# Joining the phases of an eight-core RG-LRU and gated-DeltaNet layer, and one conversion moved to GpSimd

### What does this kernel compute?

```python
def hybrid_layer(x, ...):
    u = rms_norm(x, norm_pre)
    z = u @ w_in                       # 8208 columns
    lru_x, lru_gate, gdn_qkv, gdn_gate, gdn_b, gdn_a, m_lru, m_gdn = split(z)

    lru_xc = causal_depthwise_conv(lru_x, lru_conv_buf, lru_conv_w) + lru_conv_b   # width 4
    # rg_lru, 8 blocks of 128 channels; x32 is lru_xc in float32
    r  = sigmoid(x32_block @ wa + ba)
    ig = sigmoid(x32_block @ wx + bx)
    log_a = 8 * r * log_sigmoid(a_logit)
    a = where(reset, 0, exp(log_a))
    b = where(reset, 1, sqrt(-expm1(2 * log_a))) * ig * x32
    h[t] = a[t] * h[t-1] + b[t]
    lru_out = h * silu(lru_gate)

    q, k, v = split(silu(causal_depthwise_conv(gdn_qkv, gdn_conv_buf, gdn_conv_w)))
    beta = sigmoid(gdn_b)
    g = -exp(A_log) * softplus(gdn_a + dt_bias)
    o, S = gated_delta_rule_chunked(l2norm(q), l2norm(k), v, g, beta, S0)
    gdn_out = rms_norm(o) * silu(gdn_gate)

    merged = sigmoid(m_lru) * (lru_out @ w_br_lru) + sigmoid(m_gdn) * (gdn_out @ w_br_gdn)
    return x + rms_norm(merged @ w_out, norm_post), new_states
```

### What does the change do?

The input phase no longer has a block: its engine programs are handed to the DeltaNet phase, which runs them first. What came at its end (beta and g, their sums, the split into bf16 rows, the transposes of rows and of the loaded states) becomes tasks in `gdn_order`. The diagonals are built in the input program, the weights are loaded after given x tiles, and the states after the x tiles. RG-LRU and output share one block; the first 16 products of the output phase get an order of their own, in which products of `xn` and `gdn_out` come ahead of those of `lru_out`, and each of the four kinds of product has its own semaphore. In the RG-LRU, `xf` is now made by ScalarE from PSUM and `xh` by GpSimd from `xf`. The SBUF allocations of the joined phases are put in another order.

```diff
@@ gdn_order
+    for t, task in ((-0.9, "zs"), (-0.8, "beta"), (-0.2, "soft"), (0.4, "g"), (4.9, "cum"), (5.2, "gexp"), (5.4, "split")):
+        put(t, task, 0)
+    for i in range(6):
+        put(9.3 + 0.8 * i, "rtr", 0, i)
+        put(9.4 + 0.8 * i, "rcp", 0, i)
+    for b in range(5):
+        put(16.0 + 2.1 * b, "stt", 0, b)
+        put(16.6 + 2.1 * b, "stc", 0, b)
@@ lru_order
-        put(t1 + 3.0, "xh", g, s)
-        put(t1 + 3.7, "xf", g, s)
+        put(t1 + 3.0, "xf", g, s)
+        put(t1 + 3.7, "xh", g, s)
@@ phase_a, sync
-                    elif i == 7:
-                        st_in.up(e.dma_start(out=st_c[:, 0:D], in_=self.slc), 16)
...
+            q.wait_ge(x16s, NT - 2)
+            st_in.up(e.dma_start(out=st_c[:, D:D + 3072], in_=self.sgc), 16)
...
@@ phase_a, gpsimd
-                for j in (1, 0, 2, 3):
-                    for hh in range(2):
-                        self.load_w(e, hh, j, self.winr[16 + 8 * j + hh])
                 q.wait_ge(blks, 1)
...
+            q.wait_ge(vecs_in, 16)
+            diags(e)
+            for n, j in ((8, 1), (NT - 3, 0), (NT - 1, 2), (NT, 3)):
+                q.wait_ge(x16s, n)
+                for hh in range(2):
+                    self.load_w(e, hh, j, self.winr[16 + 8 * j + hh])
@@ phase_gdn, tensor
+                first["pe"](e, q)
                 for task in order:
                     nm, k = task[0], task[1]
-                    if nm == "proj":
+                    if nm in ("cum", "rtr", "stt"):
+                        first[nm](e, q, *task[2:])
+                    elif nm == "proj":
...
                     elif nm == "tr":
+                        q.wait_ge(first["stc"], 5)
@@ phase_lru, gpsimd
+                elif nm == "xh":
+                    i, n = slot(g, s), ntok(s)
+                    q.wait_ge(*done("xf", g, s))
+                    q.wait_ge(S["ri"], i - 1)
+                    S[nm].up(e.tensor_copy(out=xh[i % 2][:, 0:n], in_=xf[i % 2][:, 0:n]))
@@ phase_lru, scalar
-                    elif nm == "xh":
-                        i, n = slot(g, s), ntok(s)
-                        q.wait_ge(*done("cv", g, s))
-                        q.wait_ge(S["ri"], i - 1)
-                        S[nm].up(e.activation(out=xh[i % 2][:, 0:n], in_=self.bank(4 + i % 2, 0, n), func=AF.Identity, bias=V[:, V_LCB + g:V_LCB + g + 1]))
+                elif nm == "xf":
+                    i, n = slot(g, s), ntok(s)
+                    q.wait_ge(*done("cv", g, s))
+                    q.wait_ge(S["b1"], i - 1)
+                    q.wait_ge(S["xh"], i - 1)
+                    S[nm].up(e.activation(out=xf[i % 2][:, 0:n], in_=self.bank(4 + i % 2, 0, n), func=AF.Identity, bias=V[:, V_LCB + g:V_LCB + g + 1]))
@@ phase_lru, vector
-                    if nm == "xf":
-                        i, n = slot(g, s), ntok(s)
-                        q.wait_ge(*done("xh", g, s))
-                        q.wait_ge(S["b1"], i - 1)
-                        S[nm].up(e.tensor_scalar(out=xf[i % 2][:, 0:n], in0=self.bank(4 + i % 2, 0, n), scalar1=V[:, V_LCB + g:V_LCB + g + 1], scalar2=None,
-                                                 op0=ALU.add))
@@ phase_out
+        prods = [(0, 0), (0, 1), (1, 0), (1, 1), (0, 3), (1, 3), (2, 0), (2, 1), (3, 0), (3, 1), (0, 2), (1, 2), (2, 3), (2, 2), (3, 3), (3, 2)]
+        prods += [(u, j) for u in range(4, NU) for j in range(4)]
@@ phase_out, tensor
+            for u, j in prods:
...
+                if u >= 2:
+                    q.wait_ge(*((a_t, 2 * (u - 2) + j + 1) if j < 2 else (v_t, 2 * (u - 2) + j - 1)))
+                else:
+                    q.wait_ge(*lru_done(("za", "gm", "xf", "th")[j], 7, 4))
+                if j == 2:
+                    q.wait_ge(*lru_done("ou", 7, 0 if s < 2 else 1))
@@ phase_out, scalar / vector / gpsimd, ahead of their first task
+            q.wait_ge(*lru_done("cv", 7, 4))
+            q.wait_ge(*lru_done("ou", 7, 1))
+            q.wait_ge(*lru_done("ri", 7, 4))
```

More of the change, by code:

```diff
@@ L297, in build @@
             self.persistent()
[L298 to L302, removed]
             with ExitStack() as ph:
-                self.phase_gdn(ph)
+                first = self.phase_a(ph)
+            with ExitStack() as ph:
+                self.phase_gdn(ph, first)
                 self.end_phase()
@@ L307, in build, with lru_and_out, _ @@
             with ExitStack() as ph:
-                self.phase_lru(ph)
-                self.end_phase()
+                lru = self.phase_lru(ph)
             with ExitStack() as ph:
-                self.phase_out(ph)
+                out = self.phase_out(ph, lru[4])
+                self.lru_and_out(lru, out)
                 self.end_phase()
         return nc
+    def lru_and_out(self, lru, out):
+        with self.nc.Block() as block:
+            @block.gpsimd
+            def _(e):
+                q = Eng(e, self.seen["pool"])
+                lru[0](e, q)
+                out[0](e, q)
+            @block.sync
+            def _(e):
+                out[4](e, Eng(e, self.seen["sp"]))
+            @block.tensor
+            def _(e):
+                q = Eng(e, self.seen["pe"])
+                lru[1](e, q)
+                out[1](e, q)
+            @block.scalar
+            def _(e):
+                q = Eng(e, self.seen["act"])
+                lru[2](e, q)
+                out[2](e, q)
+            @block.vector
+            def _(e):
+                q = Eng(e, self.seen["dve"])
+                lru[3](e, q)
+                out[3](e, q)
     def io(self):
@@ new lines, in act @@
+        def act(e, q):
+            for i in range(NT):
+                c = ss[:, i:i + 1]
+                q.wait_ge(xin[i % NB], 16 * (i // NB + 1))
+                q.wait_ge(av, av.n)
+                av.up(e.activation(out=junk[:], in_=xt[i % NB][:], func=AF.Square, accum_out=c))
+                q.wait_ge(av, av.n)
+                av.up(e.activation(out=c, in_=c, func=AF.Ln, scale=1.0 / D, bias=EPS))
+                q.wait_ge(av, av.n)
+                rs.up(e.activation(out=c, in_=c, func=AF.Exp, scale=-0.5))
+                if i == 5:
+                    q.wait_ge(blkp, 1)
+                    blks.up(e.copy(out=blk[:], in_=self.bank(7, 0, 128)))
+                elif i == 8:
+                    q.wait_ge(loaded, 32)
+                    q.wait_ge(vecs_in, 16)
+                    logA.up(e.activation(out=clru[:], in_=self.vecs[:, V_LAL:V_LAL + 8], func=AF.Exp, scale=-1.0))
+                    q.wait_ge(logA, 1)
+                    logA.up(e.activation(out=clru[:], in_=clru[:], func=AF.Ln, bias=1.0))
+                    logA.up(e.activation(out=alog[:], in_=alog[:], func=AF.Exp))
@@ new lines, in a_stc, with dve, evac @@
+        def a_stc(e, q, b):
+            q.wait_ge(stp, b + 1)
+            if b < 4:
+                dst = self.lcT[:] if b == 3 else self.gcT[:, b * 8:b * 8 + 8, 3:51]
+                stc.up(e.copy(out=dst, in_=self.bank(2 + b, 0, 384).rearrange("p (g s) -> p g s", s=48)))
+            else:
+                stc.up(e.mul(out=self.h0T[:], in_=self.bank(7, 128, 256).rearrange("p (g s) -> p g s", s=16), mul=2.0))
+        def dve(e, q):
+            def evac(i):
+                q.wait_ge(xtr, i + 1)
+                q.wait_ge(vecs_in, 16)
+                xns.up(e.tensor_tensor(out=self.xn[:, :, i * 128:(i + 1) * 128],
+                                       in0=self.bank16(i % 2).rearrange("p (k t) -> p k t", t=128),
+                                       in1=self.vecs[:, V_NPRE:V_NPRE + 8].unsqueeze(2).broadcast_to([128, KC, 128]), op=ALU.mult))
+            for i in range(NT):
+                q.wait_ge(rs, i + 1)
+                q.wait_ge(xtr, i - NB + 1)
+                x16s.up(e.tensor_scalar(out=x16[i % NB][:], in0=xt[i % NB][:], scalar1=ss[:, i:i + 1], scalar2=None, op0=ALU.mult))
+                if i > 0:
+                    evac(i - 1)
+            evac(NT - 1)
+            q.wait_ge(logA, 3)
+            consts.up(e.tensor_scalar(out=self.negA[:], in0=alog[:], scalar1=-1.0, scalar2=None, op0=ALU.mult))
@@ new lines, in v_rcp, with pe, zmm @@
+        def v_rcp(e, q, i):
+            a, b = i // 3, i % 3
+            n = min(1024, TT - b * 1024)
+            q.wait_ge(rtr, i + 1)
+            rcp.up(e.tensor_copy(out=gst[a][:, b * 1024:b * 1024 + n], in_=self.bank16((2, 7, 6)[b])[0:48, 0:n]))
+        def pe(e, q):
+            def zmm(i):
+                q.wait_ge(xns, i + 1)
+                for k in range(KC):
+                    ins = e.matmul(self.bank(2, i * 16, i * 16 + 16), lhsT=self.xn[:, k, i * 128:(i + 1) * 128], rhs=wba[:, k, :],
+                                   start=(k == 0), stop=(k == KC - 1))
+                zp.up(ins)
+            q.wait_ge(ident, 1)
+            for i in range(NT):
+                q.wait_ge(x16s, i + 1)
+                q.wait_ge(xns, i - 1)
+                for k in range(KC):
```

(194 more changed lines are left out.)

793 lines of the change are left out of this document (271 added, 522 removed).

### Where does the old version spend its time?

The page is one execution under the profiler, slowest core; times in us unless marked ns, Lnnn a source line. Parts: engine busy times, 40 slices in busy tenths (PEclk is TensorE's granted clock), DMA queues, the critical chain, the costliest instruction groups (busy, mean ns, idle before and its releaser), DMA issues. The chain is left out here.

```text
span 1544.8 us, 29998 instructions; the slowest of 8 cores (1536.7 to 1544.8 us)
## 1 busy us (share of the span) xinstructions
PE 1252.6 (81%) x9102; PEld 775.2 (50%) x9102; DVE 808.7 (52%) x1584; ACT 794.5 (51%) x1770; POOL 587.2 (38%) x884
## 2 busy tenths in 40 slices
PE   2589887888977888877888875788878399999996
PEld 2536556465655565565555564444434144444443
DVE  3615666546666446667356575366776711221236
ACT  3536665645665546657366662277767421111156
POOL 3054445345444525463444352133233222232147
PEclk9999996989998989989899986699989699999999
DMA  9300004021013011022020041110010122331067
GB/s 209 103 13 2 2 2 84 6 56 29 2 20 65 6 55 30 2 37 49 12 77 2 16 69 31 56 28 14 15 28 14 30 39 35 76 55 28 1 222 265
DMA packets 46886, 72.81 MB, mean 47 GB/s; under 512 B 3924, under 2 KB 25660, under 8 KB 46556
## 3 DMA queue, kind: packets, MB, share of 16 engines
q1 hardware_dynamic: 34636, 47.26, 10.0%
q0 software_dynamic: 12096, 23.63, 9.5%
HBM read 75.35 MB, written 19.15 MB: 61 GB/s over the span
## 5 line engine op out<-in xcount | busy, mean ns | idle before, releaser
L947 PE MATMUL ps<-s_xn,s_w 128*128 128x512 bf16 (+1 forms) x1280 | 272.1, 358 | 40.4 <-ACT s_gzb L1261 9.6
L947 PEld LDWEIGHTS ps<-s_xn,s_w 128*128 128x128 bf16 x1280 | 113.4, 101 | 148.1 <-issue 60.3
L1168 DVE TENSOR_TENSOR s_gpy<-ps,s_gpy 128x512 bf16<-128x512 f32 (+1 forms) x200 | 134.0, 676 | 93.4 <-PE ps L1028 92.2
L1788 DVE SCALAR_TENSOR_TENSOR s_mt<-s_ms,ps 128x512 f32<-128x512 f32 (+1 forms) x80 | 48.6, 608 | 190.7 <-PE ps L1723 190.7
L1503 PE MATMUL ps<-s_xn,s_w 128*128 128x512 bf16 (+1 forms) x640 | 141.5, 370 | 3.4 <-PEq L795 3.4
L962 PE MATMUL ps<-s_gzb,s_gdg 128*128 128x512 f32 (+1 forms) x480 | 135.5, 407 | 9.1 <-DVE s_gzb L1132 2.8
L1723 PE MATMUL ps<-s_xn,s_w 128*128 128x512 bf16 (+1 forms) x640 | 127.1, 353 | 16.8 <-PEq L1442 16.8
L1762 ACT ACTIVATE s_ms<-ps 128x512 f32<-128x512 f32 (+1 forms) x80 | 42.7, 534 | 190.3 <-PE ps L1723 190.2
L1671 POOL TENSOR_TENSOR s_merged<-s_mt 128x512 bf16<-128x512 f32 (+1 forms) x40 | 44.2, 1105 | 180.1 <-DVE s_mt L1788 179.2
L1028 PE MATMUL ps<-s_gpy,s_gpt 128*128 128x128 bf16 x784 | 81.8, 230 | 35.0 <-ACT s_gpy L1316 19.9
L867 POOL TENSOR_TENSOR s_gsq<-s_gkq 128x512 bf16<-128x512 bf16 (+1 forms) x80 | 72.9, 911 | 96.7 <-ACT s_gkq L1280 96.6
(11 more groups left out here) (273 smaller groups left out, 2792.3 us busy)
## 6 DMA issues: line engine op xcount, KB each, us to landing
s_w<-winr POOLq DMA_DIRECT2D x64, 256.0 KB, 4.4
s_xt<-xp SPq DMA_DIRECT2D x16, 512.0 KB, 9.4
s_xn<-xp SPq DMA_DIRECT2D x16, 512.0 KB, 5.8
yp<-s_xn SPq DMA_DIRECT2D x16, 512.0 KB, 4.1
o_sgs<-s_s SPq DMA_DIRECT2D x28, 256.0 KB, 2.4
s_w<-wbl POOLq DMA_DIRECT2D x8, 256.0 KB, 5.4
s_w<-wbg POOLq DMA_DIRECT2D x8, 256.0 KB, 6.1
s_wout<-wout POOLq DMA_DIRECT2D x1, 2048.0 KB, 14.7
```

Of the source, the lines that this page charges most:

```text
L947: i = e.matmul(self.bank(b, 0, c1 - c0), lhsT=W[hh][j][:, kk, :], rhs=self.xn[:, kk, c0:c1], start=(kk == 0), stop=(kk == KC - 1))
L1168: S[nm].up(e.tensor_tensor(out=py[x][lv % 2][:, 0:n, 1, :], in0=v3(self.bank(half(x, 0), 0, n * 128)), in1=py[x][(lv - 1) % 2][:, 0:n, 1, ...
L1788: v_t.up(e.scalar_tensor_tensor(out=o[u % 2][:, 0:w], in0=t[u % 2][:, 0:w], scalar=1.0, in1=self.bank(4 + 2 * j + u % 2, 0, w), op0=ALU.ad ...
```

### How long did it take before?

| | before |
|---|---|
| median of 3 runs | 1547.21 us (1546.73 to 1616.91) |
| the profiled execution | 1546.35 us, span of its slowest core 1544.8 us |
| cores of that execution | 1536.7 to 1544.8 us, granted clock 0.919 to 0.928 |
| TensorE matmuls busy | 1252.6 us (81%) |
| VectorE / ScalarE / GpSimd busy | 808.7 / 794.5 / 587.2 us |
| DMA | 72.81 MB, mean 47 GB/s |

### What was expected?

The prediction took TensorE to set the time, busy 1252.6 of 1544.8 us. It summed 1547 - 18 (first border) - 18 (second border) - 4 (RG-LRU) = 1507 us, range 1487 to 1529.

### Faster or slower?

Faster: a run takes 0.89% less time than it did.

| | before | after |
|---|---|---|
| median | 1546.97 us (4 runs) | 1532.54 us (4 runs, 1532.30 to 1534.73) |
| ratio to before, 95% interval | | 0.9911 [0.9891, 0.9930] |
| the profiled execution | 1546.35 us, span 1544.8 us | 1532.65 us, span 1531.1 us |
| cores of that execution | 1536.7 to 1544.8 us | 1522.3 to 1531.1 us |

The kernel is faster by 0.9%, some 14 us. The forecast was 1507 us, 40 us less than before, with a range up to 1529; the measured time lies above it.

A forecast was written before the change was run, and what follows sets the result against it.

The forecast's parts named there:

- the first border: Input phase to DeltaNet phase: projection some 17 us earlier, x tiles 6 us sooner, 5 us given back; 18 us gained.
- I count a gain of 4 us: RG-LRU: the convolution's wait goes and VectorE has forty copies fewer, but the operand's chain through POOL is longer; net 4 us.
- the strongest way to the other side: RG-LRU: POOL, stuck before the square of a, delivers the operand late; TensorE loses some 45 us, time 1552 us.
- the borders: Input to DeltaNet, and RG-LRU to output: joining the phases at both places was to gain 18 us each.
- the estimate of 0.6 to 1.1 us for 512 columns: RG-LRU: time of the operand's pass through POOL, estimated from its 1989 ns for 1024 columns of two operands.
- The convolution's wait for VectorE's fp32 copy: RG-LRU: 17.8 us of TensorE waiting in 200 us, claimed to go.
- the closed gap: Between input and DeltaNet phases: TensorE's short gate-sum work moves into DeltaNet's order, so the first projection starts some 17 us earlier.
- 6 by estimate: Input phase: weight loads moved behind the x tiles bring those tiles in 6 us sooner.
- 5 forecast: DeltaNet phase: 5 us given back for transposes and sums that now stand between projections.
- the second border: RG-LRU to output: ten products of 1.90 us each fill about 20 us of empty TensorE; 18 us counted.

### Why was the prediction wrong?

The forecast was 1507 us: 18 us from joining the input phase to the DeltaNet phase (the first border), 18 from joining the RG-LRU to the output phase (the second), and 4 from the RG-LRU, where the bf16 operand of TensorE's gate products is now converted by GpSimd from an fp32 value made by ScalarE. The kernel took 1532.5. The step that failed is the last one, "I count a gain of 4 us": the RG-LRU became 23.4 us longer (228.2 to 251.6).

**The main cause** is the place of that conversion in GpSimd's in-order queue. GpSimd also has to do the square of a (1.9 to 2.1 us), which itself waits for VectorE's output step or ScalarE's exponential, and it does so just ahead of two of five conversions. Behind a square that had waited for the exponential (eight places) TensorE stood for 1.5 to 2.1 us, behind one that had waited for the output step (seven) for 1.8 to 4.2; at these 15 places it stood for 32.9 us in all. With the square moved behind that conversion and nothing else changed, the 32.9 us became 8.0, the kernel took 1510.0 us and the RG-LRU 226.9. That is 24.7 of the 25.8 us that lay between the new route and the old one (ScalarE makes the operand, VectorE the fp32 value), which took 225.8 us with both borders joined. With VectorE's scans replaced by reductions the move was worth the same 24.7 us (234.3 to 209.6). In the order lists the square passes these 15 conversions and nothing else, so it is no gain of another engine's order.

**The prediction had this mechanism in hand and gave it away.** It named it as the strongest way to the other side: GpSimd "stuck in order in front of the square", the operand "2 us late sixteen times and 1 us late in the other cases", 45 us, 1552 us in all. There were 15 such places, 2.2 us each in the mean. Of the other 25 conversions seven cost 3.8 to 4.0 us each, the rest next to nothing, in the mean 1.1 us. So 16 x 2 + 24 x 1 = 56 us would have been close to the 60.9 us measured. But 38.8 us of waits of the old route went away, and the net is 22.1. The 45 us are neither of the two, and with 36 us from the borders they give 1556, not 1552. The sum itself took a gain of 4 us, as if the queue would not delay anything, though the profile of before had GpSimd standing 95.3 us in 200 before that square and the order list puts a conversion right behind it. GpSimd stood for half its time on someone else's result, so a delay of what was put behind it was the likely case and no tail risk. With the 24.7 us that the place of the square cost, the sum would have been 1547 - 36 + 25 = 1536 us.

**The price of the conversion was above the estimate of 0.6 to 1.1 us for 512 columns**: 1.28 us in the mean. The 18 wide ones away from scans took 0.61 us, the 14 beside a scan 1.81 to 2.54. (The 1.08 us that 43.3 us for all 40 give includes eight of 128 columns, at 0.29.) One row of the trace of before, from the RG-LRU, showed that GpSimd is slow at times:

```profile
L1464 POOL CAST s_lzb<-s_lcT 128x48 fp32r<-128x48 f32 x7 | 13.5, 1934 | 0.0
```
48 columns on GpSimd at 1.93 us in the mean. The first of these casts, with no scan beside it, took 0.23 us, and each of the next, started during a scan, 2.22. The Trainium skill (SBUF — State Buffer, "Who interferes with whom") has the rule: a VectorE instruction with two SBUF inputs and a GpSimd instruction that reads SBUF exclude each other, whichever starts first, and a reduction does not contend. The trace agrees on each count: scans lengthen conversions to 1.81 us and more, a square that started 0.09 us earlier lengthens a scan from 2.56 to 4.22, and beside reductions the conversions take 0.61.

**That exclusion is real but was not what the difference between the routes hung on.** Without the scans the new route still waited 22.6 us more than the old one, against 22.1 with them, and with the order mended and conversions beside scans still at up to 1.82 us it was only 1.1 us behind. How much the exclusion costs by itself is not settled. Taking out the scans shortened the phase by 17.3 us on the new route and by 22.7 on the old one, but a part of that was a faster TensorE: on the old route its products took 174.0 instead of 185.8 us, at a granted clock of 0.98 instead of 0.92. The old route pays for the exclusion too: before the change, seven of the eight second scans took 4.22 us beside the square.

**The forecast gain of the route was there, and small.** The convolution's wait for VectorE's fp32 copy, 22.5 us over the phase, went to zero, as forecast; the gate products' wait for their operand rose from 16.3 to 60.9. Even with the order mended the route only breaks even (226.9 against 225.8), because the wait moved to the operand (36.9 us) as fast as it left the convolution.

**The borders came as forecast, 37.6 us against 36.** The first projection started 28.4 us earlier: 17.5 from the closed gap (17 forecast) and 10.9 from an earlier end of the input work (6 by estimate for x tiles that come in sooner; the last one landed 9.4 us sooner). Of that 7.9 us came back in the DeltaNet phase on this core (5 forecast); over the eight cores, each compared with itself, it was -0.4 to 8.4 us, 3.8 in the mean. The gap at the second border went from 17.2 to 0.1 us (18 forecast). With both borders joined and the old route the kernel took 1512.6 us, a ratio of 0.9776.

### What carries over to other kernels?

Before you hand a step of the critical chain to an engine that seems idle, list what stands ahead of it in that engine's order and what each of those waits for: idle time spent waiting in order is not free time. The cure can be one place in the order: here it brought back all but about 1 us of the 25.8 that the new route had cost, though it made the route no better than the old one. When you price a wait that a new route brings, subtract the waits that the old route had at the same step. And look in the profile for an instruction form whose mean is far above its size: here it was the sign that two engines held each other up. Before you run a reordering as a test, compare the orders that each engine gets; they may be the same.

### What did the runs show of the hardware?

- GpSimd and VectorE exclude each other in both directions: a 128 x 512 conversion from fp32 to bf16 takes 0.61 us alone, and in the kernel after 1.81 to 2.54 us when it starts during a scan, where it ends 0.4 us after the scan; a 128 x 1152 scan takes 2.56 us alone and 4.22 behind a square. A reduction over 1152 columns took 1.35 us beside the square and 1.35 with no GpSimd instruction beside it.
- The spans of GpSimd could be trusted here: after a conversion ended a waiting TensorE started 0.25 to 0.43 us later, after spans of 0.61 us as of 2.54.
- A lower granted clock went with a longer last stage. With both borders joined and the old conversion route, in the profiled execution, which was the longest of its four, cores 6 and 7 took 81.5 and 81.8 us for the stage from the last projection to the end, at a granted clock of 0.80. The six other cores, with the same program, took 73.3 to 76.3 us, and the slowest core of the kernel after took 75.2 at 0.95. So this is not shown to come from the change. Core 7, then the kernel after (columns: stretch, its length, busy PE, PEld, DVE, ACT, POOL, then PEclk, DMA share, GB/s):

```profile
1435.10:1516.90 81.80, 73.11 (x293) 31.65 (x290) 27.69 (x25) 46.51 (x103) 38.32 (x18) 0.80 0.71 230
```
```profile
1455.90:1531.10 75.20, 61.28 (x292) 28.23 (x290) 35.63 (x25) 45.99 (x103) 41.44 (x18) 0.95 0.75 250
```
  What lowers the clock there was not tried.
